# Transposes by DMA instead of TensorE, and the convolution as fused products and sums on VectorE, in a hybrid decoder layer

### What does this kernel compute?

```python
def hybrid_layer(x, c, ...):                       # x (16, 2048, 1024) float32
    shift, scale, gate = split(silu(c) @ w_ada + b_ada)
    h = rms_norm(x, norm_g) * (1 + scale) + shift
    xl, gl, q, k, v, ga = split(h @ w_in)          # six parts of 512 columns
    xl = causal_depthwise_conv(xl, conv_w, conv_b) # 4 taps along the sequence
    y_lru = rg_lru(xl, ...) * silu(gl)             # block-diagonal gates, linear recurrence
    q, k = rms_norm(q per head), rms_norm(k per head)
    y_att = moba_attention(q, k, v) * silu(ga)     # own block of 256 keys (causal) + best 3 past blocks
    return x + gate * (concat([y_lru, y_att]) @ w_out)
```

### What does the change do?

The normalised rows and the attention output are transposed by DMA transposes from SP, SBUF to SBUF; the scale and shift becomes a pass in place over HT ("mo"). HT and YA get two buffers, HN goes from four row tiles to two. The convolution's last tap and bias are one ScalarE pass from the projection's PSUM bank; the other three taps are three `scalar_tensor_tensor` passes on VectorE. The diagonal matrices go. The weights of the gate are loaded into a part of KV that is not in use yet, so that W_out is loaded without waiting for the gate. SP has an order of its own, and the order strings of all engines are new.

```diff
 # pe
-            elif k == "tr":
-                pair, half = i // 2, i % 2
-                w.wait_ge(d_hn, (n, pair * 2 + 1))
-                for kk in range(4):
-                    for u in range(2):
-                        o = e.transpose(w16(st)[:, kk * 256 + u * 128:kk * 256 + u * 128 + 128],
-                                        HN[:, pair * 2 + u, (half * 4 + kk) * 128:(half * 4 + kk + 1) * 128], IDENT)
-            elif k == "cv":
-                for jj in range(4):
-                    o = e.matmul(wb(st)[:, :], DW[:, i * 4 + jj, :], XL[:, i % 2, jj:jj + 512], start=(jj == 0), stop=(jj == 3))
-            elif k == "yt":
-                for hp in range(4):
-                    for qt in range(2):
-                        o = e.transpose(w16(st)[:, hp * 256 + qt * 128:hp * 256 + (qt + 1) * 128], Y[:, hp, qt, :], IDENT)
 # act
             if k == "xl":
-                w.wait_ge(p_w, wn("tr", n - 1, i // 2 * 2 + 1))
+                w.wait_ge(ld_h[(i + 2) % 4], h_before(n, i))
             elif k == "cv":
-                e.activation(LS[i % 2]["XC"], wb(st)[:, :], AF.Identity, bias=PAR[:, P_CONVB + i:P_CONVB + i + 1]) \
+                e.activation(LS[i % 2]["XC"], W[m % 3][:, :], AF.Identity, bias=PAR[:, P_CONVB + i:P_CONVB + i + 1],
+                             scale=PAR[:, P_CONVW + i * 4 + 3:P_CONVW + i * 4 + 4]) \
-            elif k == "yt":
-                e.activation(YA[:].rearrange("p h n -> p (h n)"), w16(st)[:, :], AF.Copy).then_inc(a_w.sem, a_w.tick(m))
 # dve
-            elif k == "tr":
-                for kk in range(4):
-                    kt = half * 4 + kk
-                    o = e.tensor_scalar(HT[:, kt, pair * 256:(pair + 1) * 256], w16(st)[:, kk * 256:(kk + 1) * 256],
-                                        AMOD[:, kt, s:s + 1], ADAF[:, kt, s:s + 1], ALU.mult, ALU.add)
+            elif k == "mo":
+                for u in (i * 2, i * 2 + 1):
+                    w.wait_ge(ld_h[u], (n, u))
+                for kt in range(8):
+                    h = HT[:, n % 2, kt, i * 256:(i + 1) * 256]
+                    o = e.tensor_scalar(h, h, AMOD[:, kt, n // 4:n // 4 + 1], ADAF[:, kt, n // 4:n // 4 + 1], ALU.mult, ALU.add)
-            elif k == "cv":
-                w.wait_ge(a_w, wnum["zx", n, i])
+            elif k in ("c2", "c1", "cv"):
+                t = {"c2": 2, "c1": 1, "cv": 0}[k]
+                XC = LS[i % 2]["XC"]
+                w.wait_ge(a_lru, ("xl", n, i))
+                w.wait_ge(d_lru, ("t%d" % (t + 1), n, i))
+                e.scalar_tensor_tensor(XC, XL[:, i % 2, t:t + 512], PAR[:, P_CONVW + i * 4 + t:P_CONVW + i * 4 + t + 1], XC,
+                                       ALU.mult, ALU.add).then_inc(d_lru.sem, d_lru.tick(("t%d" % t, n, i)))
 # sp
+            elif k == "ht":
+                w.wait_ge(d_hn, (n, i))
+                for z in ("zq", "zk", "zx", "zl"):
+                    w.wait_ge(p_w, wn(z, n - 2, 3))
+                for z in ("zv", "zg"):
+                    w.wait_ge(p_w, wn(z, n - 2, i))
+                e.dma_start_transpose(out=HT[:, n % 2, :, i * 128:(i + 1) * 128], in_=HN[:, i % 2, :]) \
+                    .then_inc(ld_h[i].sem, ld_h[i].tick((n, i)))
+            elif k == "yd":
+                B, hp = i // 4, i % 4
+                w.wait_ge(d_y, i)
+                w.wait_ge(p_w, wn("ou", B - 2, 3))
+                e.dma_start_transpose(out=YA[:, B % 2, hp, :].rearrange("p (a q) -> p a q", a=2),
+                                      in_=Y[:, hp, :, :].rearrange("p a q -> p (a q)")).then_inc(ld_y[hp].sem, ld_y[hp].tick(B))
```

More of the change, by code:

```diff
@@ L85 @@
[L85 to L89, removed]
@@ new lines @@
+    "lonmmnonmmnfminnojfnmmddfbnnmmbngmmnemnbennhmmgcnmkmnijmconmglbmhnnbnmminongmjognommnhhbnmmnbmmngnegnhmmnbnmmngc"
+    "hmmnhnenmmhncknjmminfnommnommnlnomndnmmindnjmmnfnmmnonnmmfononmmenmnmnmmnfnmkmnonmmnnmmnijnmmnenmmnlmnmndnmmndnm"
+    "binmmnogjnnmmfnmmnfnmmnhfmnfnmdmnbnmnengmmbnmmnbnjmmingenmnhmngmmnboinmmnhjonmmongbenmnogmmnnmnjmmhhnbnimcgnchde"
+    "bmcgchdnhmcnimmjndmbnoognbbgmmongohecbnchbgmeghmnmihjmfhnnbbgnmmndimogohcfnhdmmjnbmnfgfmonnechnmmonnemmndmmonnim"
+    "jmndbmoigjboohbnngbngbhmcgnmmgenhnbmmnhbmmgnehnmbngnmimhgnjcmhdnhnmkjincnfolommffnmmnfmmnnommnddendnnmmoncnmmbnm"
@@ new lines @@
+    "ngkmmnijbnmmneobnmmghnlgmncnmmnbnijmmngonhbnmmhonmmhgnobnmmngcmmnenmnebnmmhningmnhmjmnbnmmgnfimmnnhhdkjnnmmcnool"
+    "nmmdemnnmmnnmmnonmmndnmnmnmmnonmmknfnmminnmnmjnmmnenmmlnmnonnmmonimmnonmmnmnnmmnnmnmmndnonmmfmnjnmnmmnnmmnfnmmnm"
+    "nnmnmmnonmmnonmmnmnnmnmmnmnmnonnooooo")
+ACT_ORDER = (
+    "aaaaccaccabbbbabbbamdmdegegdahjdifmfibhjkfmmegafcicbhmegbjbmmihjkbbmmegcmmcafehgbimfmdjbafhmmjkidmfbmmegdmmcamim"
+    "eghdjbbhijbmkbmcmmbmmbcaegmcbmmbfmhmdmmaiegmmdmmljmmammfmhjifkddmmfbmmmbmemgbegmmcmmihcjamlbmmbmhmjimkmmmmbbmmeg"
+    "mmbmmacmmegmmcmimhafmmjlmmmdmhmammdfmmijmmfkmmmmemgmmfmammmmimmhemmlmgmdmjmmdhbmmjmmfimmfmmkmffmmdbmaemgmbmmbimh"
+    "memmgmjbmhammjikmmbegmmmmimmabhccjdmegbcamcdmcmhidmjbkbmbmamegcbcbmegmhijfmmbbmadhjkcmmfdmibfmfammegmcmmmedgmmha"
+    "imdbjhjibkbmmbbmcmamegbmmbmemgbmhmmijcdmmihacfjlkmmfmmffmmamddmegmmdcmmbmmmhjibemmgbmmmlcmmbhimmjbmmkmmbmmcmegmm"
+    "egbmmhmmmibmmfhmmdimmcjjlkmmmmmmmdemmgmmmmdmmfmmmmimmhemmgmjmlmhmmjmmmmmmmmkdmmmmmmimmffmmmmmmmmmmmmmmmm")
@@ new lines @@
+DVE_ORDER = (
+    "bcbcbicbcaddbbccefeifefgefgegfbehfggehfhcgkhbdgcktlmnklmnkbijctjeiftodovgpqrjplvbmnjqtoerifclemfneivtfgohvgthpef"
+    "eqpfrgqglgmhnjrtblecfumjtkngiobeujduufcuuogkiptjqefrtlkgmpnqurdlkmbneeofthefofugcetgfppgheqiefrgtfbqlgmfengecfji"
+    "grtgksbtuclkmtunubhjhcuoojddktkpjiqepfqerrtlehmfgnsuifltmengoiieuftbofuucggpqeetfrfgpqlemfnbgtgrgcsbutjuclmnukth"
+    "hbkjhhicooujiutupqrpqlmntujstrddblmnkckietufjoojgtpijjqpkeqrrbflmneetifcoghhflmneughbucoutfpqrelfmnugogpibechfqg"
+    "driklemftngibtkgtdtokcteuufpepfeqfuugrtqbelgrfmenfgcgtlgjmteneftkbhfuuhgchgojpdkqeojfptjbruiqltgucrtminlkudmhnke"
+    "ufioteobugufechfepgieqfftrbpgqgelfetrmgneflgmfctnggksjbhhuuitocopjqpjjrdukbtchkqldmktnuefsetriuefgflmntoehifgoue"
+    "guigftpuqepfqrrlmntegfglmnefotjggksuuithhhpqopkrtulqmnkutjrsitolmnutuuuktpqopqtjjrruuttuuuuuu")
@@ L113, in rows @@
+POOL_ORDER = (
+    "aaaafaabcbcbcbcbcbceadbcdaadfbcdadbcbdcbcbdcbcedabcdabcdbcdabcdbcbcbcdbcabcbcdbcdadaddbcdbcbdcbcabcdbcbcdbacdada"
+    "dddadbcdadbcbcadbcbcbcdabcdbcdddadbcbcbcadbcbcddbacbcdbadcddbcabcdbcbacbdcbcdbcbcdadaddbcbdcbcbcdbdcbcbcdbcddddd"
+    "dddd")
+SP_ORDER = (
+    "bbbbfaaabeabebabaccbbccacccacbdebadeabcccddfaeecbcabdccbdeecccacddebacecabdaebcccadcdecbdbcaceeabaccdcdbeebacccd"
+    "eaacbdecccfbbadcecbcadeadeccdbbccccaebadcbdccececdcdedccedececccccdeddceeccdedd")
 def rows():
@@ L125, in rows @@
     qk = [("qk", H, g) for H in range(64) for g in range(G0[H], G0[H + 1])]
-    yt = [("yt", 0, B) for B in range(16)]
     ou = [("ou", B, x) for B in range(16) for x in range(4)]
-    pe = [ada, row("tr"), zqk, row("zv"), row("zg"), row("zx"), row("zl"), ss, bc, row("cv"), row("gr"), row("gi"), sel,
-          mt, qk, [("pv", H, g) for k, H, g in qk], yt, ou, gate]
+    pe = [ada, zqk, row("zv"), row("zg"), row("zx"), row("zl"), ss, bc, row("gr"), row("gi"), sel,
+          mt, qk, [("pv", H, g) for k, H, g in qk], ou, gate]
     act = [row("xl"), zqk, row("zv"), row("zg"), row("zx"), row("zl"), row("cv"), row("gr"), row("gi"), row("gx"),
-           [("sq", n, p) for n in range(NT) for p in range(2)], mt, yt, qk]
-    dve = [ada, row("xl"), row("xn"), row("tr"), zqk, ss, bc, [("km", n, i) for n, i in q_ if i >= 4], row("zx"), row("zl"),
-           row("zg"), row("cv"), row("gi"), row("s1"), row("s2"), row("s3"), sel,
+           [("sq", n, p) for n in range(NT) for p in range(2)], mt, qk]
+    dve = [ada, row("xl"), row("xn"), [("mo", n, p) for n in range(NT) for p in range(2)], zqk, ss, bc, [("km", n, i) for n, i in q_ if i >= 4], row("zx"), row("zl"),
+           row("zg"), row("c2"), row("c1"), row("cv"), row("gi"), row("s1"), row("s2"), row("s3"), sel,
            [("fin", 0, H) for H in range(64)], ou, gate]
-    pool = [row("xl"), ss, row("rx", q_), [("tri", H, G0[H + 1] - 1) for H in range(64)], [("ones", 0, 0), ("wo", 0, 0)]]
-    return pe, act, dve, pool
+    pool = [row("xl"), ss, row("rx", q_), [("tri", H, G0[H + 1] - 1) for H in range(64)], [("ones", 0, 0), ("ones", 0, 1)], [("wg", 0, 0), ("wo", 0, 0)]]
+    sp = [row("xd", us[4:]), row("ht"), [("yd", 0, H) for H in range(64)], [("st", B, a) for B in range(16) for a in range(2)],
+          [("rl", B, a) for B in range(16) for a in range(2)], [("gl", 0, x) for x in range(3)]]
+    return pe, act, dve, pool, sp
 def orders():
     out = []
-    for order, row in zip((PE_ORDER, ACT_ORDER, DVE_ORDER, POOL_ORDER), rows()):
+    for order, row in zip((PE_ORDER, ACT_ORDER, DVE_ORDER, POOL_ORDER, SP_ORDER), rows()):
         at, plan = [0] * len(row), []
@@ L179, in build_program @@
     YL = sb("YL", [128, 2, 4, 512], BF16)
-    HT = sb("HT", [128, 8, 512], BF16)
+    HT = sb("HT", [128, 2, 8, 512], BF16)
```

(154 more changed lines are left out.)

75 lines of the change are left out of this document (16 added, 59 removed).

### Where does the old version spend its time?

One profiled execution on the slowest core, in us unless ns is written; L12 is line 12 of the kernel. 1 busy time (PEld: TensorE's weight loads), 2 busy tenths in 40 slices (PEclk: granted clock), 3 DMA queues, 4 the chain that ended last, 5 costly groups with the idle time before them and its releaser, 6 DMA issues.

```text
span 829.6 us, 20607 instructions; the slowest of 8 cores (825.7 to 829.6 us)
## 1 busy us (share of the span) xinstructions
PE 758.0 (91%) x7056; PEld 404.2 (49%) x7056; DVE 545.1 (66%) x1204; ACT 595.5 (72%) x781; POOL 275.8 (33%) x261
## 2 busy tenths in 40 slices
PE   0277899999999999999999999999999999999895
PEld 0233344545555555555555554545555555555452
DVE  0226587688877867667466788777778767546343
ACT  2113658766878787889899756778778797989970
POOL 9008124523650245211123445503651145111000
PEclk9999999999999999999999999999999999999997
DMA  8999914541203112231101313231203011120212
GB/s 176 174 200 176 132 52 86 119 153 53 78 27 128 27 50 80 75 106 53 53 26 45 110 31 114 87 128 53 77 27 103 27 53 53 30 74 27 78 41 113
DMA packets 24486, 68.33 MB, mean 82 GB/s; under 512 B 2241, under 2 KB 8513, under 8 KB 24386
## 3 DMA queue, kind: packets, MB, share of 16 engines
q1 hardware_dynamic: 14402, 51.55, 18.4%
q0 software_dynamic: 9984, 15.47, 12.8%
HBM read 65.70 MB, written 16.78 MB: 99 GB/s over the span
## 4 chain that ended last, share of the span: by engine, by line
PE 81%; DMA 6%; ACT 4%; DVE 3%; issue 3%; POOL 2%; another core or an unknown queue 0%; DVEq 0%; ACTq 0%; SPq 0%; POOLq 0%
PE W L367 24%; PE W L507 13%; PE W L392 11%; PE OB L487 9%; PE S L460 8%; DMA WI<-w_in 5%; PE S L466 4%; PE W L411 3%; ACT PT L595 2%; PE W L403 2%; PE W L359 2%; PE W L416 2%; PE W L422 1%; PE W L398 1%; PE W L496 1%
## 5 line engine op out<-in xcount | busy, mean ns | idle before, releaser
L367 PE MATMUL W<-HT,WI 128*128 128x512 bf16 x1024 | 240.6, 381 | 8.3 <-DMA WI<-w_in 6.3
L595 ACT ACTIVATE PT<-S 128x1024 bf16<-128x1024 f32 x224 | 222.5, 1023 | 29.1 <-PE S L466 19.1
L868 POOL TENSOR_TENSOR PT<-PT,CB 128x512 bf16<-128x512 bf16 x64 | 80.7, 1262 | 305.3 <-ACT PT L591 305.3
L856 POOL TENSOR_TENSOR RSC<-SM 128x8 bf16<-128x8 f32 x64 | 114.6, 1792 | 117.1 <-DVE SM L661 116.9
L367 PEld LDWEIGHTS W<-HT,WI 128*128 128x128 bf16 x1024 | 94.7, 98 | 114.3 <-issue 16.2
L487 PEld LDWEIGHTS OB<-KV,PT 128*128 128x128 bf16 x2176 | 90.4, 97 | 54.4 <-issue 31.4
L487 PE MATMUL OB<-KV,PT 128*128 128x65 bf16 x2176 | 108.5, 193 | 6.3 <-ACT PT L595 2.7
L392 PE MATMUL W<-WI,HT 128*128 128x512 bf16 x480 | 113.0, 379 | 0.2 <-ACT KV L536 0.2
L460 PE MATMUL S<-QR,KV 64*128 64x256 bf16 (+1 forms) x1152 | 101.0, 266 | 3.3 <-ACT PT L595 3.3
L656 DVE COPY TMP<-W 128x512 f32<-128x512 f32 x64 | 44.0, 689 | 43.1 <-ACT SQ L530 37.3
L507 PE MATMUL W<-WO,YL 128*128 128x512 bf16 x256 | 67.4, 387 | 1.5 <-ACT YA L582 1.3
(11 more groups left out here) (113 smaller groups left out, 1059.9 us busy)
## 6 DMA issues: line engine op xcount, KB each, us to landing
X<-x SPq DMA_DIRECT2D x63, 512.0 KB, 3.9
out<-X SPq DMA_DIRECT2D x32, 512.0 KB, 2.7
WI<-w_in POOLq DMA_DIRECT2D x5, 1024.0 KB, 58.0
KV<-w_ada POOLq DMA_DIRECT2D x8, 512.0 KB, 24.4
WO<-w_ada POOLq DMA_DIRECT2D x8, 256.0 KB, 78.7
WO<-w_out POOLq DMA_DIRECT2D x1, 2048.0 KB, 17.7
WI<-w_in POOLq DMA_DIRECT2D x8, 128.0 KB, 34.3
PT<-x SPq DMA_DIRECT2D x1, 512.0 KB, 23.3
```

The costliest lines, as they stand in the source:

```text
L367: o = e.matmul(wb(st)[:, :], WI[:, kt, ft * 128:(ft + 1) * 128], HT[:, kt, :], start=(kt == 0), stop=(kt == 7))
L595: e.activation(PT[:, g % 2, :], S[g % 2][:, :], AF.Exp).then_inc(a_ex.sem, a_ex.tick(g))
L856: e.tensor_tensor(RSC[:, c:c + 8], sm(S_SSQS + c, S_SSQS + c + 8), bcast(sm(S_NHALF), [[0, 8]]), ALU.pow).then_inc(g_rsc.sem, g_rsc.tick(( ...
L868: e.tensor_tensor(p, p, bcast(TRI, [[0, 2], [0, 2], [1, 128]]), ALU.mult).then_inc(g_tri.sem, g_tri.tick(H))
```

### How long did it take before?

| what | before |
|---|---|
| time, median of 3 runs | 831.27 us (831.18 to 832.2) |
| the profiled execution, its own time | 831.22 us |
| its span on the profiled core | 829.6 us |
| PE busy | 758.0 us (91%) |
| DVE busy | 545.1 us (66%) |
| ACT busy | 595.5 us (72%) |
| POOL busy | 275.8 us (33%) |
| ACT, copies of the transposed output into YA | 16.4 us |

### What happened to the run time?

The edit cost 4.2% of the run time.

| kernel | median, us | ratio to the kernel before, 95% interval |
|---|---|---|
| before | 831.22 (830.37 to 832.2) | 1 |
| changed | 866.6 (864.46 to 922.66) | 1.0417 (1.0379 to 1.0454) |

The change made the kernel 4.2% slower. The profiled execution took 864.46 us; the span of its slowest core is 862.9 us.

What follows compares the result with a forecast made beforehand. The prediction took TensorE as the limit in the middle of the kernel: 831.3 - 63.4 + 15 + 8 + 3 = 794 us, less some 5 us of small waits gives 789, between 768 and 822.

Steps and rivals of the forecast that it cites:

- TensorE has 63.4 us less to do, and all of it is on the path: Mid-kernel TensorE limit: removing convolution products (32.9 us), row transposes (20.7) and attention-output transposes (9.8) saves 63.4 us of time.
- The start costs 8 us: At the start, the first tile's four DMA transposes go in two rounds amid the weight loads, adding 8 us.
- VectorE becomes nearly as tight as TensorE, 15 us: Between 200 and 320 us VectorE has about 106 us of work, TensorE about 109; 15 us is given back.
- The end costs 3 us: At the end, a DMA stands between the last attention output and the last projection, adding 3 us.
- TensorE's small waits go, 5 us to the good: TensorE's small waits around the transposes go and store and load scheduling changes, saving some 5 us.
- The way to slower, slow transposes on one queue throughout, about 865 us: Transposes take 15 us (32 large) and 5 us (64 small) on one queue; projections wait: about 865 us; slower 0.17.

### Why was the prediction wrong?

The forecast was 789 us, faster by 42; measured was 866.6, slower by 35. The main cause of the loss is the start. The transposes of the first two token tiles went onto DMA engines that were full of weight loads, and TensorE stood still until they landed. With the transposes of these two tiles (8 of 32 large ones) put back on TensorE, and four row buffers, the kernel took 842.2 us: the loss fell from 4.2% to 0.9%, about 27 of 35 us. Four row buffers alone left 3.1% (one run), the first tile's transposes alone on TensorE 2.1%.

The start is not the whole miss. Even with the transposes mended the kernel is 0.9% slower than before (839 us beside 831), where the forecast without its 8 us for the start would be 781 us. So the larger part, some 58 us, is a gain that did not come.

- **TensorE has 63.4 us less to do, and all of it is on the path: the step that failed by most.** The forecast added the busy times of the three groups of products and transposes that leave TensorE. Their instructions overlap those of their neighbours in the trace: counted without them, TensorE's busy time in the kernel before is 45.8 us shorter. Measured, it fell by 31.3 us; the clock, below, is by estimate 8 us of the rest. And busy time is not time. With 96 of the convolution's 128 products left out of the kernel before and nothing else changed, the group lost 20.5 us, TensorE 13.4, and the time 4.3 us (ratio 0.9946). A TensorE busy for 118.4 of 120 us looked like the limit; but each engine runs a fixed order with waits, and two thirds of what was freed came back as idle time. The Trainium skill, "Perfetto Trace Analysis", section "Identifying the Most-Contended Engine", says that the busy share of matmuls is not a good measure of how close a kernel is to its roofline, because pipelined instructions look smaller in the trace. The run agrees that the busy share misleads, with 20.5 us of a group's busy time against 4.3 us; that instructions look smaller, no run here shows.

- **The start costs 8 us: the right mechanism, far too small.** The forecast named the first tile's transposes, in two rounds amid the weights, and priced the round at less than the one loaded DMA on record, 23.3 us for a 512 KB load. Amid the weights the transposes took 12.3 to 29.8 us to land, and the first V projection came 24.9 us later (69.6 against 44.7 us). The forecast left out that the second tile's transposes fall into the rest of the weight loads (19.0 us for one), and that in-order engines hand the delay on: ScalarE stood for 43.4 us behind these landings. By 200 us TensorE had idled 41.4 us more than in the kernel before. With four row buffers instead of two the first projection came only 2.9 us sooner, so for this wait the two rounds were not the point; the crowded DMA engines were.

- **TensorE's clock dropped as well, which the forecast did not have.** Between 80 and 200 us the granted clock was 0.89 of full, against 1.00 in the kernel before. TensorE had stood still for 29.8 us up to 69.6 and for 8.0 us up to 104. Eight projection products took 3.53 us at 120 us and 1.73 us at 132: the 1.2 GHz level against the one of 2.4. In all, 25.5 us of TensorE's busy time lay at the lower level, 9.2 in the kernel before; at half the speed that is by estimate 8 us more of busy time. With the first two tiles back on TensorE the clock of that stretch was 0.97.

- **VectorE becomes nearly as tight as TensorE, 15 us: nothing speaks against the size.** Its total of 609.0 us lies under the forecast's 616, and between 200 and 320 us it had 106.3 us of work, as forecast. TensorE had 114.1 there, not 109 (106.5, had the forecast counted its lost work by the same 1.5 tiles as VectorE's). With two of VectorE's three new passes per tile left out the loss fell from 4.2% to 3.0%, about 10 us.

- **The end costs 3 us: nothing speaks against it.** Behind 780 us TensorE's idle time rose from about 12 to 15 us, in a longer stretch; the longest wait of an output projection for a transposed block there was 2.2 us.

- **TensorE's small waits go, 5 us to the good: the wrong way.** The waits around its transposes went (none but that for the first rows was over 2.8 us), but others came: behind 200 us its idle time rose from 21.8 to 45.1 us.

- **The way to slower, slow transposes on one queue throughout, about 865 us: its number was met by luck, its mechanism was not.** Off the start a large transpose landed in 3.8 us, not 15. The Trainium skill, "Advanced Engine Details and Errata", section "X-Bar Transpose (TRN2)", says that transpose DMAs are as fast as regular ones; by the medians here a transpose of 256 KB (128x1024 numbers of two bytes) takes 4.4 us from issue to landing and a load of 512 KB from HBM 4.5, so about half as fast by bytes. The Trainium skill, "DMA: Bandwidth & Descriptors", section "Issuing engines are not separate DMA queues", says that DMAs from SP and from GpSimd run on the same 16 engines and interleave; the trace agrees: as long as GpSimd's weight loads land, up to 107.1 us, SP's large transposes take 12.3 to 29.8 us, and behind 200 us 3.0 to 6.2.

What stays open: with the start mended, TensorE still idles 28 us more behind 200 us than in the kernel before (49.9 against 21.8). The largest single item, 8.4 us in three waits, is for DMA transposes of the attention output. VectorE's passes are part of it. The rest is spread over many short waits, and which of them (SP's issue order, the order strings, ScalarE) carries it was not separated. The new order with the convolution back on TensorE was not run; in the old order the convolution's move alone made the kernel before 8% slower. That fewer weight loads alone would make the transposes quick at the start was not tried either; it rests on the landing times while weights land and later.

### What carries over to other kernels?

Price an engine's removed work by how much shorter its busy time is when it is counted without that work (45.8 us here, where the groups add up to 63.4), and better by leaving some of the work out: here 20.5 us of a group's busy time were worth 4.3 us of time. Before work moves onto the DMA queue, look at when its first use falls: a transfer that lands in 4 us in mid-kernel took up to 30 us amid the weight loads, and the first tiles, where nothing hides it, can keep the old way. A fixed order made for short latencies hands each late landing on to every engine behind it.

### What did the runs show of the hardware?

A DMA transpose costs its issuing queue 1.24 us where a plain load costs 0.33, and the 96 transposes raised the packets under 512 B from 2,241 to 54,353. Amid the weight loads the issue of one alone took 16.3 us, and 19.2 with four row buffers. A VectorE scale and shift of 128x256 bf16 from SBUF to SBUF took 343 ns in the median (332 to 1,287, 380 on average), against 404 ns from PSUM before.
